# First attention's opening units among the products of the compression; low parts of the second head by VectorE

**Trace summary.** One profiled execution on the slowest core, in us unless ns is written; L12 is line 12 of the kernel. 1 busy time (PEld: TensorE's weight loads), 2 busy tenths in 40 slices (PEclk: granted clock), 3 DMA queues, 4 the chain that ended last, 5 costly groups with the idle time before them and its releaser, 6 DMA issues.

```text
span 1814.3 us, 22832 instructions
## 1 busy us (share of the span) xinstructions
PE 1762.8 (97%) x9171; PEld 1361.1 (75%) x9171; DVE 1026.8 (57%) x1637; ACT 632.4 (35%) x1055; POOL 85.3 (5%) x92
## 2 busy tenths in 40 slices
PE   7999999999989999999999999999999999999899
PEld 6888888887765667867888888888888666645677
DVE  5665444356567665437444457633444677756764
ACT  4221222231147761333222233312224566325631
POOL 0000000000013320000000000000000200011100
PEclk9999999899989999999999999999999999999999
DMA  6545332253200003212433233333332333201212
GB/s 216 183 161 189 115 102 86 64 174 108 70 1 2 2 1 116 82 59 70 111 98 93 93 99 93 92 90 109 101 94 80 91 100 94 87 23 36 79 56 87
DMA packets 232428, 163.60 MB, mean 90 GB/s; under 512 B 9372, under 2 KB 220548, under 8 KB 232196
## 3 DMA queue, kind: packets, MB, share of 16 engines
q1 hardware_dynamic: 230004, 157.95, 28.6%
q10 hardware_dynamic: 2320, 4.20, 0.6%
HBM read 155.84 MB, written 6.29 MB: 89 GB/s over the span
## 4 chain that ended last, share of the span: by engine, by line
PE 90%; DVE 6%; POOL 2%; issue 1%; ACT 0%; SPq 0%; DMA 0%; DVEq 0%
PE bank L969 25%; PE bank L971 24%; PE bank L970 24%; DVE bank L1981 3%; PE bank L1226 2%; PE bank L1250 1%; PE bank L1214 1%; PE bank L1393 1%; PE bank L1041 1%; PE bank L1048 1%; PE bank L1307 1%; PE bank L1512 1%; POOL Pm L521 1%; PE bank L1510 1%; PE bank L1523 1%
## 5 line engine op out<-in xcount | busy, mean ns | idle before, releaser
L969 PE MATMUL bank<-h_hi,w_hi 128*128 128x512 f32 x1200 | 479.1, 399 | 5.3 <-POOL h_lo L528 4.0
L970 PE MATMUL bank<-h_lo,w_hi 128*128 128x512 f32 x1200 | 468.1, 390 | 0.0
L971 PE MATMUL bank<-h_hi,w_lo 128*128 128x512 f32 x1200 | 468.0, 390 | 0.0
L582 ACT ACTIVATE w_hi<-w_raw 128x2048 fp32r<-128x2048 f32 (+3 forms) x134 | 236.8, 1767 | 524.9 <-PE bank L971 524.9
L1617 DVE TENSOR_TENSOR w_lo<-w_raw,w_hi 128x2048 fp32r<-128x2048 f32 (+3 forms) x134 | 283.4, 2115 | 60.4 <-ACT w_hi L582 58.0
L969 PEld LDWEIGHTS bank<-h_hi,w_hi 128*128 128x128 f32 x1200 | 225.6, 188 | 68.0 <-issue 17.7
L970 PEld LDWEIGHTS bank<-h_lo,w_hi 128*128 128x128 f32 x1200 | 225.7, 188 | 49.5 <-issue 4.1
L971 PEld LDWEIGHTS bank<-h_hi,w_lo 128*128 128x128 f32 x1200 | 225.7, 188 | 47.8
L969 PE MATMUL bank<-u_hi,w_hi 128*128 128x512 f32 x352 | 138.2, 393 | 0.0
L971 PE MATMUL bank<-u_hi,w_lo 128*128 128x512 f32 x352 | 137.9, 392 | 0.0
L970 PE MATMUL bank<-u_lo,w_hi 128*128 128x512 f32 x352 | 137.9, 392 | 0.0
(11 more groups left out here) (400 smaller groups left out, 2415.5 us busy)
## 6 DMA issues: line engine op xcount, KB each, us to landing
w_raw<-in_w_in SPq DMA_DIRECT2D x28, 1024.0 KB, 5.1
w_raw<-in_ffn_w_gate SPq DMA_DIRECT2D x44, 512.0 KB, 3.6
w_raw<-in_ffn_w_up SPq DMA_DIRECT2D x44, 512.0 KB, 4.7
w_raw<-in_ffn_w_down SPq DMA_DIRECT2D x32, 704.0 KB, 4.4
ada_w<-in_ada_w SPq DMA_DIRECT2D x16, 768.0 KB, 6.0
w_raw<-in_w_in SPq DMA_DIRECT2D x19, 512.0 KB, 3.9
w_raw<-in_w_out SPq DMA_DIRECT2D x8, 1024.0 KB, 5.0
w_raw<-in_w_branch_nsa SPq DMA_DIRECT2D x8, 512.0 KB, 5.3
```

Source lines behind the costliest of these rows:

```text
L582: act.activation(w_hi[s % 2][:, 0:n], w_raw[s % 2][:, 0:n], ACT.Copy).then_inc(s_hi, 1)
L969: pe.matmul(o, l[0], r[0], start=first, stop=False)
L970: pe.matmul(o, l[0], r[1], start=False, stop=False)
L971: return pe.matmul(o, l[1], r[0], start=False, stop=last)
```

**Old kernel.**

| what | value |
|---|---|
| median of 3 runs | 1815.5 us (1813.28 to 1816.88) |
| profiled execution: its own time | 1816.23 us |
| profiled execution: span of the trace | 1814.3 us |
| TensorE busy | 1762.8 us, 97% |
| VectorE busy | 1026.8 us, 57% |
| ScalarE busy | 632.4 us, 35% |
| GpSimd busy | 85.3 us, 5% |
| chain that ended last, by engine | PE 90%, DVE 6%, POOL 2%, issue 1% |
| granted TensorE clock, mean | 0.991 of full speed |

**Reference program.**

```python
def compress(tok, w1, w2):                       # tokens in blocks of 32, stride 16
    blk = tok[:, :, cmp_idx] + pos_emb
    blk = blk.reshape(B, G, n_cmp, CMP_BLOCK * dh)
    return jax.nn.gelu(blk @ w1) @ w2
kc = _rope(compress(k_cmp, ck_w1, ck_w2), cmp_end, ROPE_DIM, ROPE_THETA)
vc = compress(v_cmp, cv_w1, cv_w2)
...
o_c = softmax(qc @ kc.T * scale) @ vc            # "compressed" branch, all 16 heads
...                                              # o_s, o_w: two ordinary branches of 512 keys
out = g_c * o_c + g_s * o_s + g_w * o_w

x = _rmsnorm(x, final_norm)                      # end of the first block
...
h = _rms_norm(x, norm_g) * (1.0 + scale) + shift # head of the second block
proj = h @ w_in
```

**Change tried.** The opening units' scores are put behind the first quarter of the compression's products (chunks 8 to 11), half of them (0 to 7) behind these scores, and chunks 12 to 15 into the first two rounds of the units; the gelu work moves two units down, and ordinary and compressed units swap places. In the second head's norm VectorE writes the low parts in turn with `hn`, in place of GpSimd; TensorE adds the last of the eight tiles to the root's sum as a second matmul, in place of a VectorE addition.

```diff
--- before.py
+++ after.py
@@ -496,8 +496,8 @@
         second = pair_units(1, (3, 2, 1, 0))
         UNITS = pair_units(0, range(NT))
         for t in range(NT):
-            UNITS += [(None, t, None), second[t]]
-        COMPRESSED = len(UNITS) - 2
+            UNITS += [second[t], (None, t, None)]
+        COMPRESSED = len(UNITS) - 1
         UNITS += second[4:]
         for hp in range(2, 8):
             UNITS += pair_units(hp, range(NT))
@@ -523,9 +523,6 @@
             for u in range(U0):
                 if UNITS[u][0] is not None:
                     weigh(u)
-            for k in range(KD):
-                pool.wait_ge(sem("h_hi_ready"), 3 * KD + k + 1)
-                pool.tensor_sub(h_lo[:, k, :], hn[k % 4][:, :], h_hi[:, k, :]).then_inc(sem("h_ready"), 1)
             pool.wait_ge(sem("hidden_ready"), 1)
             for i in range(16):
                 t = i % 4
@@ -743,6 +740,8 @@
                 act.wait_ge(sem("nm_ready"), attended(u))
                 if u >= 2:
                     act.wait_ge(sem("pt_full"), u - 1)
+                else:
+                    act.wait_ge(sem("w1v_used"), u + 1)
                 for i in range(maps):
                     last = act.activation(Pm[u % 2][:, i, 0:n], bank[2 * (u % 2) + i][:, 0:n], ACT.Exp,
                                           bias=mstat[:, u % 2, 2 + i:3 + i], scale=scale,
@@ -778,7 +777,7 @@
             for u in range(U0):
                 if u + 1 < U0:
                     exps1(u + 1)
-                if u == 0:
+                if u == 2:
                     act.wait_ge(sem("gelu_in"), 1)
                     act.activation(gl[1][:, :], gl[0][:, :], ACT.Tanh, scale=0.7978845608028654).then_inc(sem("gelu_tanh"), 1)
                 evac1(u)
@@ -1010,8 +1009,10 @@
 
             def big_norm(n):
                 if n == 3:
-                    pe.wait_ge(sem("sqg_added"), 7)
-                    pe.matmul(bank[4][:, :], ones, sqgsum[:, :], start=True, stop=True).then_inc(sem("gmm"), 1)
+                    pe.wait_ge(sem("sqg_added"), 6)
+                    pe.matmul(bank[4][:, :], ones, sqgsum[:, :], start=True, stop=False)
+                    pe.wait_ge(sem("nsqg"), KD)
+                    pe.matmul(bank[4][:, :], ones, sqg[(KD - 1) % 2][:, :], start=False, stop=True).then_inc(sem("gmm"), 1)
                 pe.wait_ge(sem("sq_added"), 7 * n)
                 if n:
                     pe.wait_ge(sem("nstd"), n)
@@ -1173,13 +1174,13 @@
             pe.wait_ge(sem("posT_ready"), 1)
             pe.wait_ge(sem("T2_ready"), 9)
 
-            for c in range(16):
+            def compress(c, first=False, last=False):
                 for pos in range(2):
                     for i in range(2):
                         w = w1[:, c, :] if i == 0 else w1v[0][:, c, :] if c < 8 else w1v[c // 4 - 1][:, c % 4, :]
                         tokens = posT[:, c:c + 1].to_broadcast([P, NROW]) if pos else T2[:, i, 2 * c:2 * c + 16 * (NROW - 1) + 1:16]
-                        ins = pe.matmul(bank[7][64 * i:64 * i + NROW, 0:256], tokens, w, start=c + pos == 0, stop=c + pos == 16)
-            ins.then_inc(sem("cmp_hid"), 1)
+                        ins = pe.matmul(bank[7][64 * i:64 * i + NROW, 0:256], tokens, w, start=first and pos == 0, stop=last and pos == 1)
+                return ins
 
             def turn_hidden():
                 pe.wait_ge(sem("hid_cmp_ready"), 1)
@@ -1260,20 +1261,31 @@
                             ins = pe.matmul(place(e, t), vcz[:, h % 4, hp // 4, :], pTc[:, t, h // 4, :], start=False, stop=t == NT - 1)
                     ins.then_inc(sem("pair_full"), 1)
 
+            for c in range(8, 12):
+                ins = compress(c, first=c == 8)
+            ins.then_inc(sem("w1v_used"), 1)
             pe.wait_ge(acc_free, first_acc["rqk"])
             scores(0)
             scores(1)
+            for c in range(8):
+                ins = compress(c)
+            ins.then_inc(sem("w1v_used"), 1)
             for u in range(U0):
                 if u + 2 < U0:
                     scores(u + 2)
                 turn1(u)
                 if u:
                     values(u - 1)
-                if u == 1:
+                if u < 2:
+                    for c in (12 + 2 * u, 13 + 2 * u):
+                        ins = compress(c, last=c == 15)
+                    if u == 1:
+                        ins.then_inc(sem("cmp_hid"), 1)
+                if u == 3:
                     turn_hidden()
-                if u == 2:
+                if u == 4:
                     compressed()
-                if u == 4:
+                if u == 5:
                     pe.wait_ge(sem("kcr_ready"), 1)
                     rotate(kcr[:, :, :], C_ROTN, 64)
             values(U0 - 1)
@@ -1635,7 +1647,7 @@
 
                 s_, t_ = (sq_w, sqsum_w) if n == 2 else (sq, sqsum)
                 dve.wait_ge(sem("dve_seq"), count.get("dve_seq", 0))
-                if n == 3:
+                if n == 3 and k < KD - 1:
                     dve.wait_ge(sem("nsqg"), k + 1)
                     done(dve.tensor_add(sqgsum[:, :], (sqg[0] if k == 1 else sqgsum)[:, :], sqg[k % 2][:, :]), "sqg_added")
                 dve.wait_ge(sem("nsq"), 8 * n - 8 + k + 1)
@@ -1667,12 +1679,18 @@
 
             def final_norm():
 
+                def low3(k):
+                    dve.wait_ge(sem("h_hi_ready"), 3 * KD + k + 1)
+                    tick(dve.tensor_sub(h_lo[:, k, :], hn[k % 4][:, :], h_hi[:, k, :]), "h_ready")
                 dve.wait_ge(sem("token_std"), 1)
                 for k in range(KD):
                     if k >= 4:
                         dve.wait_ge(sem("h_ready"), 3 * KD + k - 3)
                     dve.wait_ge(sem("xg_ready"), k + 1)
                     tick(dve.scalar_tensor_tensor(hn[k % 4][:, :], std[:, :], col[:, G_MOD + k:G_MOD + k + 1], xg[:, k, :], ALU.mult, ALU.add), "hn_ready")
+                    if k:
+                        low3(k - 1)
+                low3(KD - 1)
                 weights_low()
                 steps_two()
                 done(dve.reciprocal(rsx[:, :], std[:, :]), "rs_ready")
@@ -2012,24 +2030,25 @@
             dve.wait_ge(sem("gates_ready"), 4)
             peaks(0)
             peaks(1)
-            gelu_in()
             for u in range(U0):
                 if UNITS[u][0] is None:
                     cmp_weigh(u, UNITS[u][1])
                 else:
                     sums(u, 2)
                     weigh_second(u)
+                if u == 2:
+                    gelu_in()
+                if u == 3:
+                    gelu_out()
                 if u - 3 in FULL_AT:
                     pair_high(FULL_AT[u - 3])
                 if u - 4 in FULL_AT:
                     pair_low(FULL_AT[u - 4])
                 if u + 2 < U0:
                     peaks(u + 2)
-                if u == 0:
-                    gelu_out()
-                if u == 1:
+                if u == 3:
                     hidden_rows()
-                if u == 3:
+                if u == 4:
                     compressed_rows()
                 if u == 5:
                     compressed_rope()
```

**Estimate beforehand.** The kernel was taken as bound by TensorE, leading 90% of the chain, except in two stretches where it waits; 1815.5 - 6 (first attention) - 3 (second head) = 1806.5 us, range 1802.5 to 1811.5.

**Effect.** Run time stayed within half a per cent, down by 0.23%.

The kernel after took 1809.76 us (median of 20 runs, 1807.4 to 1814.66), the kernel before, run beside it, 1815.24 us (20 runs, 1810.94 to 1817.59). The ratio is 0.9977, with a 95% interval of 0.997 to 0.9985: about 4 us less (2.7 to 5.4), or 5.5 us by the medians. The profiled execution took 1814.15 us, with a span of 1812.3 us, and so is one of the slower ones; it shows only 2.0 us less than the one before.

What follows compares the result with a forecast made beforehand.

Steps and rivals of the forecast that it cites:

- The first transposes can start near 490, 10 us earlier.: First attention: with scores at about 482.4, the first unit's transposes start near 490 instead of 500.00, 10 us earlier.
- with hardly any product: First attention before: TensorE was said to have hardly any product for 6.7 us, until transposes at 500.00.
- I keep 6 us of the 10.: First attention: of the 10 us earlier start, 6 us were forecast to remain as gain.
- the whole give-back: First attention: last quarter (3.5 us) partly in gaps, gelu's input (2.9 us), second unit's exponentials waiting; 6 of 10 us kept.
- Gelu's input now sits between units 2 and 4, which wait for VectorE.: First attention: gelu's input, 2.9 us of VectorE, moves between units that wait for VectorE, giving back some gain.
- The rival that I named: First attention: gelu's input and swapped units stall the ring of units, costing over 10 us: 1820 us; slower by over 0.2%, 0.03.
- The swap is neutral within 1 us.: First attention: swapping compressed and ordinary units should change the time by no more than 1 us.
- 3 us saved, perhaps 2.5: Second head's normalization: products start near 1440.0 instead of 1441.16, and later stops, some 2 us, go; 3 us saved.
- VectorE ends near 1450, so the next slab's low part comes just in time.: Second head: VectorE alternates 16 operations, 11 us; the next slab's low part, 2.3 us, comes just about when TensorE needs it.
- The root's sum by TensorE saves nothing.: Second head: the deviation waits for ScalarE's table load (1435.62 + 1.28), when the old sum was nearly there: no saving.

**Why the prediction was right in direction and wrong in size.**

The forecast was 9 us less (1806.5 us): 6 from first attention, 3 from the second head. Measured were about 4 us less by the ratio (0.9977, 0.997 to 0.9985), 5.5 by the medians. The time, 1809.76 us, lies within the stated range, but the gain is less than half of the forecast one, and it comes from the other half of the change. That the time lies in the range is in part luck: the second head gave nearly 2 us more than I forecast and covers some of the 6 us that first attention didn't give.

**Main cause of the outcome.** The whole gain is the second head's: VectorE, which writes a low part in 0.69 us, feeds TensorE faster than GpSimd did at 1.7 us and more. With that part alone in the kernel the ratio was 0.9971 (1809.04 us); with first attention's part alone it was 1.0007 (0.9998 to 1.0016): nothing. First attention did start its units earlier, but most of the lead was work put off, not saved, and the units ran partly at half clock, as they had before. A run with 13 more products that nobody needs in TensorE's gaps shows what the half clock costs the new order: they held the clock at 1.00 in the traced stage and took the ratio from 1.0007 to 0.9983, about 4.4 us, though they are 5.8 us of added work.

**"The first transposes can start near 490, 10 us earlier."** The start is right (490.2), the 10 us are not. I took the transposes at 500.00 for the first unit's; they are the second unit's. The first unit's started at 498.36, so it starts 8.1 us earlier, and 7.5 us (12.1 against 19.6) counted from the compression's first product. The stretch of 6.7 us "with hardly any product" held them too, and two units' scores; its long gap was 2.7 us.

**"I keep 6 us of the 10."** This is the step that failed. I put the whole give-back at 4 us. The last quarter of the compression's products was to lie partly in gaps; it stands in the chain in full, 3.7 us. Gelu's input stands there in full too, 2.9 us. Taken from 7.5 us, they leave 0.9 us, an estimate; another, from the two orders with added products that held the clock (a stage of 198.4 us less 4.7 of products too many, against 192.5), is about 1 us. Measured was nothing (1.0007, from 0.4 us faster to 2.9 slower). In the traces, unit 4's transposes came 7.1 us ahead of the old order's, unit 5's 1.8 us, and unit 7's behind them; the whole stage, from the compression's first product to the first product behind first attention, was 3.4 us longer (200.0 against 196.6). Two more things are in these rounds of the loop over the units, and I had priced neither:

- *The clock.* In the traces the granted clock was 0.50 for about 14 us of the stage before, which I could have read in the windows of the kernel before and didn't look at, and for about 24 us after. It fell just behind a gap of 2.7 us in TensorE's work, ahead of unit 0's transposes, before, and inside such a gap ahead of unit 3's, behind gelu's input, after. The gap was not closed but moved. In the rounds behind it, at half clock, unit 4's transposes took 1.54 us and the compressed product 2.8 us, where with the clock held they took 0.88 and 1.5. But the old order pays for its half clock as well, and a difference between the two in it is not shown: over all runs the mean clock was 0.9926 before and 0.9924 with first attention's part alone, and at the same mean clock of 0.994 that kernel took 1814.08 to 1814.4 us and the kernel before 1812.24 to 1814.12. The Trainium skill, "TensorE: Matmul & The Clock Gate", Part 1, says that the clock of the array is halved or passed by a monitor of how busy TensorE has lately been, and that the point of change varies from run to run. The runs agree in the second: the same kernel after took 1807.4 to 1809.6 us in its nine runs at a mean clock of 0.993 or more, and 1809.3 to 1814.7 us in the eleven at 0.992 or less.
- *Waits for a product of the same round.* The compression's second half had rounds 1 to 5 before, with TensorE's product a round ahead of VectorE's copy; moved two rounds down with the same end, product and copy share round 4, and rotation and rope share round 5. VectorE stood 4.6 and 2.7 us there, for results that it had found ready before, and each time the next unit's sums stood behind it. Moving the copy and the rope a round on removed these waits (none and 0.8 us) but not, within the noise, the time: 1.0002 (0.9992 to 1.0012). How the loss divides between the work put off, the clock and these waits is not settled, as they feed one another: with the clock held, the wait of 4.6 us was 2.2 us.

**"Gelu's input now sits between units 2 and 4, which wait for VectorE."** Right, and worth its full 2.9 us: it is in the chain at 495.88 to 498.74. The rival that I named, a loop of units that stalls on gelu's input and on the swapped units and ends at 1820 us, was right about gelu's input but too large in price: with first attention's part alone the kernel took 1815.8 us.

**"The swap is neutral within 1 us."** It wasn't run by itself, but the traces bear it out: with the clock held, the lead over the old order went from 4.6 to 4.2 us across the swapped units, and behind the second pair's end nothing differs.

**Second head, "3 us saved, perhaps 2.5".** The mechanism was right, the size too small: the 48th product came 17.99 us behind the last sum of x, in place of 22.55, so 4.6 us, and 4.8 us to the end of the kernel. The start, which I put at 1.2 us earlier, came 1.06 us earlier. The rest was read from TensorE's stops at the end, 2 us, while the first products ran at 0.63 us each at half clock; I took that slowness as given in both. It wasn't a cost before: in a run of the old second head where the clock was at 1.00 all through it, the 48th product still came at 22.54 us. GpSimd set the end at either clock: 1.7 us a tile, and 3.3 us for the seventh, which ran beside VectorE's low part of the next slab and made TensorE's stop of 1.6 us at 1452.85. After, VectorE feeds a tile in about 1.3 us and TensorE sets it: 48 products in 10.9 us.

**"VectorE ends near 1450, so the next slab's low part comes just in time."** Right: TensorE went on behind the 48th product with a wait of 0.2 us for that low part (1453.77, then 1453.99).

**"The root's sum by TensorE saves nothing."** It fits: ScalarE's table load still starts 2.60 us behind the last sum of x and the deviation 3.90 us behind it (2.60 and 3.89 before). It wasn't run apart from the low parts.

**What to carry to other kernels.**

An earlier start that comes from putting work off is a gain only as far as that work later falls into idle time: compare the two orders at a point where both have done the same work. When work is moved into a gap, look where the gap goes, and at the granted clock on both sides of it: here the half clock cost a loop of small matmuls 4.4 us. When one side of a hand-over between two in-order engines is moved down a loop, see that a round stays between them; here that removed waits of 4.6 and 1.9 us, though no gain in time was shown. Where a slower engine feeds TensorE tile by tile, its pace times the tiles is the bound, and slow products inside it are no separate cost.

**What the runs showed of the hardware.**

- **A clock held by dead work.** 13 matmuls of 64 by 256 outputs over 128 rows, with zeros as the moving side, ahead of three units' transposes kept the granted clock at 1.00 for the traced stage, where it had been 0.50 for 17 us. Over all runs the mean clock rose from 0.992 to 0.997, and the kernel was 0.24% faster. 36 such products, 8 of them half as wide, kept it too in the trace, up to 540 us, and made the kernel slower (1.0021).
- **GpSimd and VectorE slow each other.** The low part of a 128x512 tile took GpSimd 1.7 us and VectorE 0.69. Beside GpSimd's, VectorE's own operation on such a tile took 1.7 to 1.8 us, and 0.7 to 0.75 with GpSimd idle. Before:

```profile
1437.81 1.42 DVE L1675 SCALAR_TENSOR_TENSOR tmp<-std,col,xg 128x512 f32<-128x512 f32 x2 [1.79 <-ACT std L643]
...
1444.88 3.49 DVE L1675 SCALAR_TENSOR_TENSOR sqg<-std,col,xg 128x512 f32<-128x512 f32 x2
...
1446.07 3.45 POOL L528 TENSOR_TENSOR h_lo<-tmp,h_hi 128x512 fp32r<-128x512 f32 x2
...
1448.29 3.38 DVE L1617 TENSOR_TENSOR w_lo<-w_raw,w_hi 128x2048 fp32r<-128x2048 f32 x1
...
1449.48 4.75 POOL L528 TENSOR_TENSOR h_lo<-sqg,h_hi 128x512 fp32r<-128x512 f32 x2
```

The first row (two in 1.42 us) stands ahead of GpSimd's start; 3.49 us for two and 3.38 us for the slab's low part, which takes 2.29 us alone, stand beside it. GpSimd's last two took 4.75 us, 3.3 of them for the one beside the slab's low part, against 3.45 for two beside the smaller operations. The Trainium skill, "GPSIMD Engine Reference", 1. Specifications, says that GpSimd's SBUF interfaces are shared with VectorE, with contention from VectorE's operations that have two SBUF inputs; these have, and the trace agrees. Taking the subtraction from GpSimd gave VectorE 8 more operations and still brought its slab's low part no later: it ended 18.1 us behind the last sum of x, 18.7 before.
